# Hybrid decoder block on eight cores: loading stage by halves, token scales on VectorE, final norm by halves with the down projection four steps behind

**Profile.** How to read it: one execution, slowest core, us unless ns; L and a number is a source line. 1 busy time by engine, 2 the same in 40 slices (tenths; PEclk the granted TensorE clock), 3 DMA queues, 4 the chain that set the end, 5 groups by cost and what they waited for, 6 DMA issues and landing times.

```text
span 599.8 us, 8810 instructions; the slowest of 8 cores (584.7 to 599.8 us)
## 1 busy us (share of the span) xinstructions
PE 560.3 (93%) x3441; PEld 486.9 (81%) x3441; DVE 374.4 (62%) x610; ACT 280.8 (47%) x388; POOL 43.8 (7%) x93
## 2 busy tenths in 40 slices
PE   3968999999999999999899999999879999999994
PEld 2846769888778889788687788888879999999993
DVE  3767553424874548275949979982923377777774
ACT  5655652225531134076555682926503355444443
POOL 5150000000000000302000020002000000000000
PEclk9979899999999999999899999999979999999999
DMA  7734007413243315756632228995989999999900
GB/s 222 243 118 162 11 0 230 157 36 105 72 140 114 120 35 160 198 163 161 158 95 78 79 53 266 318 294 172 139 311 306 328 340 330 334 328 327 341 1 35
DMA packets 40094, 106.15 MB, mean 177 GB/s; under 512 B 9347, under 2 KB 14979, under 8 KB 40054
## 3 DMA queue, kind: packets, MB, share of 16 engines
q1 hardware_dynamic: 36662, 97.97, 49.8%
q0 software_dynamic: 3392, 7.62, 6.4%
HBM read 98.50 MB, written 0.52 MB: 165 GB/s over the span
## 4 chain that ended last, share of the span: by engine, by line
PE 73%; DMA 11%; DVE 7%; ACT 5%; issue 2%; SPq 0%; POOL 0%; DVEq 0%; ACTq 0%; POOLq 0%
PE ps L1413 27%; PE ps L1379 13%; PE ps L1380 13%; PE ps L1381 13%; DMA w_raw<-wts 5%; DMA x_T<-xT 2%; PE ps L1617 2%; DMA stack<-xc_lo 2%; DMA rest_i<-mixed 2%; PE ps L1612 1%; DVE conv L1140 1%; ACT w_hi L771 1%; DVE x_sq L1056 1%; DVE w_lo L1021 1%; ACT lw L940 1%
## 5 line engine op out<-in xcount | busy, mean ns | idle before, releaser
L1413 PEld LDWEIGHTS ps<-h,w_raw 128*128 128x128 f32 x768 | 89.2, 190 | 1.8
L1413 PE MATMUL ps<-h,w_raw 128*128 128x130 f32 x768 | 89.5, 274 | 0.0
L771 ACT ACTIVATE w_hi<-w_raw 128x1024 fp32r<-128x1024 f32 (+1 forms) x55 | 55.2, 1006 | 64.0 <-PE ps L1381 42.2
L1413 PEld LDWEIGHTS ps<-hw,w_raw 128*128 128x128 f32 x688 | 79.5, 190 | 2.2 <-DVE m_a L1239 0.7
L1413 PE MATMUL ps<-hw,w_raw 128*128 128x130 f32 x688 | 80.6, 275 | 0.7 <-DVE m_a L1239 0.5
L1021 DVE TENSOR_TENSOR w_lo<-w_raw,w_hi 128x1024 fp32r<-128x1024 f32 x47 | 57.3, 1224 | 34.9 <-ACT w_hi L771 34.8
L1379 PE MATMUL ps<-h,w_hi 128*128 128x512 f32 x176 | 71.1, 404 | 0.0
L1380 PE MATMUL ps<-h,w_hi 128*128 128x512 f32 x176 | 69.8, 397 | 0.0
L1381 PE MATMUL ps<-h,w_lo 128*128 128x512 f32 x176 | 69.5, 395 | 0.0
L1140 DVE SCALAR_TENSOR_TENSOR conv<-x_at,prm,conv 128x1023 f32<-128x1023 f32 (+2 forms) x33 | 42.3, 1282 | 4.9 <-ACT conv L862 4.1
L1379 PE MATMUL ps<-w_hi,h 128*128 128x512 f32 x72 | 30.6, 425 | 10.3 <-DVE w_lo L1021 10.3
(11 more groups left out here) (279 smaller groups left out, 1060.9 us busy)
## 6 DMA issues: line engine op xcount, KB each, us to landing
w_raw<-wts SPq DMA_DIRECT2D x158, 512.0 KB, 18.5
x_T<-xT SPq DMA_DIRECT2D x8, 513.0 KB, 15.6
w_raw<-xrow SPq DMA_DIRECT2D x7, 512.0 KB, 5.6
stack<-xc_hi POOLq DMA_DIRECT2D x16, 160.0 KB, 6.7
w_raw<-wts SPq DMA_DIRECT2D x11, 128.0 KB, 10.6
w_raw<-wts SPq DMA_DIRECT2D x32, 40.0 KB
stack<-xc_lo POOLq DMA_DIRECT2D x8, 160.0 KB, 8.6
rest_r<-mixed POOLq DMA_DIRECT2D x8, 160.0 KB, 3.8
```

Of the source, the lines that this page charges most:

```text
L771: fn(hi, raw(v), ACT.Copy).then_inc(w_rounded, 1)
L1413: return mm(ps[:, bank, 0:W], raw(u)[:, at:at + P], x_part, start=start, stop=stop)
```

**Timings so far.**

| | us |
|---|---|
| time, median of 3 runs | 601.59 (599.87 to 614.27) |
| time of the profiled execution | 601.58 |
| its span, slowest of 8 cores (core 1) | 599.8 |
| spans of the other cores | 584.7 to 594.5 |
| PE busy | 560.3 (93%) |
| DVE busy | 374.4 (62%) |
| ACT busy | 280.8 (47%) |
| PE busy in 0:15, 15:30, 30:45, 45:60 of core 1 | 4.67, 15.00, 10.08, 12.23 |
| granted clock in the same stretches | 1.00, 1.00, 0.77, 0.95 |
| PE busy and granted clock in 60:75, 75:90, 90:105 | 15.00 at 0.82, 14.06 at 1.00, 15.00 at 1.00 |
| PE busy in 590:600 | 1.89 |

**Computes.**

```python
h = rms_norm(x, attn_norm)
p = h @ w_in              # q | k | v | g | f_low | x_lru | lru_gate | gate_a | gate_b
gk = log_sigmoid(f_low @ gla_wf2 + gla_bf2) / 16
o = gla_chunked(q, k, v, gk)                  # S_t = diag(exp(gk_t)) S_{t-1} + k_t^T v_t ; o_t = q_t S_t
y_a = (rms_norm(o, gla_onorm) * silu(g)) @ gla_wo
xc = causal_dwconv(x_lru, lru_conv_w, lru_conv_b)
y_b = (rg_lru(xc, ...) * gelu(lru_gate)) @ lru_wo
x = x + (sigmoid(gate_a) * y_a + sigmoid(gate_b) * y_b) @ w_out
u = causal_dwconv(rms_norm(x, ffn_norm) @ ffn_wup, ffn_conv_w, ffn_conv_b)
u_gate, u_val = split(u, 2)
x = x + (gelu(u_gate) * u_val) @ ffn_wdown
return rms_norm(x, final_norm)
```

**Change tried.**

- Load order: the later part of feature tile x0 (tokens from 512) and the first half of K0 come ahead of their other parts; K2 and K3 are in the load order behind x7, K2 in a buffer that is free from the start (the place of `conv`). The splits of x0 and K0 are by the same parts.
- First keys: five key tiles instead of six for the first four feature tiles (`kf`); the sixth (index 5) joins the seventh in steps `p0` to `p7`. `xp10` runs for both halves (`xa`, `xb`) with `sum1` ahead of the last two feature tiles of the second and `sum0` behind it; the sums have bank 5, so the projection is scaled straight from PSUM and ScalarE's copies (`xe`) are gone. Two gate units (G0, G1) come between the gate matmuls, which alternate between two PSUM banks.
- Token scales by partition: instead of nine matmuls over the squares, a second mean and a second rsqrt, VectorE multiplies `x_rs` by the identity per tile and reduces along the free axis (`rscol`).
- Feed-forward: down projection four steps behind (FFN_LAG), with the down weights split for the same step and not one ahead.
- Final norm: the square by halves, the first when the first half's last matmul is done; gain multiplied on VectorE before the scale is known; the scale applied to one half on VectorE and to the other on ScalarE.

The core of the diff:

```diff
-LOAD_ORDER = "x0 K0 x1 x2 K1 x3 x4 xp10 x5 x6 x7"
-ACT_LOAD = "h0 w h1 q0 h2 w q1 h3 q2 h4 w h5 q3 h6 q4 h7 w q5 q6 q7 w"
-DVE_LOAD = "l0 w l1 l2 w a1 l3 a2 l4 w l5 a3 l6 a4 l7 w a5 a6 a7 w"
-
-
-PE_EARLY = """sum0 kr0 z0 kr1 z1 col z2 kr2 z3 kr3 z4 kr4 z5 kr5 z6 later s0 s1 p0 s2 s3 p1 s4 G0 p2 p3 s5 Q0 Q1 s6 Q2 Q3 KW0 KW1
-KW2 KW3 G1 G2"""
-ACT_EARLY = """xe1 consts seed1 xe0 f1 seed0 zabs0 zln0 gr0 f0 zabs1 zln1 gr1 zabs2 zln2 colseed zabs3 zln3 gr2 gr3 zabs4 zln4
-zabs5 gr4 zln5 zabs6 gr5 zln6 lr e0 e1 kr0 gr6 kr1 e2 e3 e4 kr2 kr3 e5 kr4 kr5 e6 kr6 w zwabs0 zwabs1 w"""
-DVE_EARLY = """ms1 wflo newton1 scale1 ms0 flo1 newton0 zmin0 gsub0 scale0 glo0 zmin1 flo0 gsub1 zmin2 colms glo1 gsub2 zmin3
-colnewton gsub3 glo2 glo3 zmin4 gsub4 zmin5 glo4 gsub5 glo5 zmin6 llo kt0 kt1 gsub6 glo6 klo0 kt2 klo1 klo2 kt3 kt4
-out klo3 kt5 klo4 klo5 out out kt6 klo6 out out out out out out w out out zwmin0 zwmin1 w"""
+LOAD_ORDER = "xb0 Ka0 K0 x0 x1 K1 x2 x3 x4 xp10 x5 x6 x7 K2 K3 wf0"
+ACT_LOAD = "hb0 w wa0 h0 h1 q0 w h2 q1 q2 h3 w h4 h5 q3 h6 q4 h7 q5 q6 q7 w w"
+DVE_LOAD = "lb0 wa0 w l0 l1 l2 w a1 a2 l3 w l4 l5 a3 l6 l7 a4 a5 a6 a7 w w"
+
+
+PE_EARLY = """kf0 kf1 kf2 kf3 xa0 xa1 xa2 xa3 xb0 xb1 xb2 sum1 xb3 sum0 kr0 kr1 kr2 z0 G0 z1 z2 G1 z3 kr3 z4 kr4 p0 p1 z5 z6 p2
+p3 later s0 s1 s2 p4 p5 p6 s3 s4 p7 s5 s6 G2 Q0 Q1 Q2 KW0 KW1 KW2 KW3 Q3"""
+ACT_EARLY = """consts seed1 seed0 f1 f0 zabs0 zln0 zabs1 zabs2 zln1 gr0 gr1 zabs3 zabs4 zln2 zln3 zln4 gr2 zabs5 gr3 zln5 zabs6
+gr4 gr5 zln6 lr e0 e1 e2 kr0 kr1 gr6 e3 e4 e5 kr2 kr3 kr4 kr5 e6 kr6 w w zwabs0 zwabs1"""
+DVE_EARLY = """ms1 wflo ms0 newton1 newton0 scale1 scale0 flo1 flo0 zmin0 out zmin1 gsub0 gsub1 out zmin2 glo0 glo1 rscol zmin3
+gsub2 zmin4 gsub3 gsub4 zmin5 glo2 gsub5 glo3 glo4 glo5 zmin6 llo kt0 kt1 kt2 gsub6 klo0 glo6 kt3 kt4 klo1 kt5
+klo2 klo3 out out kt6 klo4 out out out w out out out out zwmin0 klo5 w klo6 zwmin1"""
...
-FFN_LAG = 3
+FFN_LAG = 4
...
-WORK = [("xp", 10)] + [("K", n) for n in range(4)] + EARLY_A + [("X", n) for n in range(PRE)] + [("V", k) for k in range(KD)]
+EARLY_DONE = {("p", 6): [("K", 0), ("K", 1)], ("p", 7): [("K", 2), ("K", 3)]}
+WORK = [("xp", 10)] + [u for s in EARLY for u in EARLY_DONE.get(s, [s] if s in EARLY_A else [])] + [("X", n) for n in range(PRE)] + [("V", k) for k in range(KD)]
...
-EARLY_SLOTS = {"x7": (168992, 1), "split4": (193632, 4), "split4b": (197728, 4), "x_ms": (187488, 4.2), "conv": (62304, 4.4)}
-RAW_SLOTS = [("raw", None, NU)] * 3 + [(home, U["xp", 10] + after, X_END + 1) for home, (_, after) in EARLY_SLOTS.items()]
+EARLY_SLOTS = {"x7": (28672, 1), "split4": (53312, 4), "split4b": (57408, 4), "x_ms": (47168, 4.2)}
+RAW_SLOTS = [("raw", None, NU)] * 3 + [("conv", None, X_END + 1)] + [(home, U["xp", 10] + after, X_END + 1) for home, (_, after) in EARLY_SLOTS.items()]
...
-LOADS = [U[s] for s in LOAD_ORDER if s in U] + [U["K", 2], U["K", 3]]
+LOADS = [U[s] for s in LOAD_ORDER if s in U]
...
-            return taken_at(u) - (1.5 if u in SPLIT_NTH and u <= MAIN_U else 0)
+            return SPLIT_NTH[u] - 5 if u in SPLITS[:5] else taken_at(u)
...
+A_SUM = sum(s[0] in OWN_STEPS for s in EARLY[:EARLY.index(("p", 0))])
...
+K_FIRST = 5
+X_FIRST = [3, 4, 5, 6, 7, 0, 1, 2]
...
+        n = A_NTH[step] - A_SUM
+        return 5 if n < 0 else 6 + n % 2
...
+    X0 = {"late": slice(HALF, TW), "early": slice(0, HALF)}
+    K0 = {"first": slice(0, HALF), "second": slice(HALF, S)}
+
+    def z_bank(j):
+        return (j + 1) % 2
...
+                    cols = K0["second"] if (name, n) == ("K", 0) else slice(0, S)
+                    sp.dma_start(dst[:, cols], src[:, cols]).then_inc(loaded, 16)
+
+            for name, n in LOAD_ORDER:
+                if name == "xb":
+                    sp.dma_start(x_T[:, 0, X0["late"]], xT[0][:, X0["late"]]).then_inc(x0_late_loaded, 16)
+                elif name == "x":
+                    toks = X0["early"] if n == 0 else slice(0, TW)
+                    sp.dma_start(x_T[:, n, toks], xT[n][:, toks]).then_inc(x_loaded[n], 16)
+                elif name == "Ka":
+                    cols = K0["first"]
+                    sp.dma_start(w_raw[SLOT[U["K", 0]]][:, cols], wts[STREAM["K", 0]][:, cols]).then_inc(k0_first_loaded, 16)
+                elif name == "wf":
+                    sp.wait_ge(wf_zeroed, 1)
+                    for at in (0, 32, 64):
+                        sp.dma_start(wf[at:at + RANK + 1, :], wf2[:, :]).then_inc(wf_loaded, 16)
                 else:
-                    load(U[step])
-            sp.wait_ge(wf_zeroed, 1)
-            for at in (0, 32, 64):
-                sp.dma_start(wf[at:at + RANK + 1, :], wf2[:, :]).then_inc(wf_loaded, 16)
+                    load(U[name, n])
             for u in LOADS:
                 if WORK[u] not in LOAD_ORDER:
                     load(u)
             for half in range(2):
                 cols = slice(half * HALF, (half + 1) * HALF)
-                sp.wait_ge(y_scaled, half + 1)
+                sp.wait_ge(*((y_scaled, 1) if half else (y_gained, 3)))
...
-            for k in range(KD):
+            pool.wait_ge(x0_late_loaded, 16)
+            for k in range(1, KD):
                 pool.wait_ge(x_loaded[k], 16)
+            pool.wait_ge(x_added, KD - 1)
...
+                elif name == "wa":
+                    act.wait_ge(k0_first_loaded, 16)
+                    cols = K0["first"]
+                    fn(w_split[0][0][:, cols], w_raw[SLOT[U["K", 0]]][:, cols], ACT.Copy).then_inc(k0_first_rounded, 1)
+                elif name == "hb":
+                    act.wait_ge(x0_late_loaded, 16)
+                    toks = X0["late"]
+                    fn(h[:, 0, 0, toks], x_T[:, 0, toks], ACT.Identity, scale=col(A_NORM)).then_inc(xg_rounded, 1)
                 elif name == "h":
                     act.wait_ge(x_loaded[n], 16)
-                    fn(h[:, 0, n, :], x_T[:, n, :], ACT.Identity, scale=col(A_NORM + n)).then_inc(xg_rounded, 1)
+                    toks = X0["early"] if n == 0 else slice(0, TW)
+                    fn(h[:, 0, n, toks], x_T[:, n, toks], ACT.Identity, scale=col(A_NORM + n)).then_inc(xg_rounded, 1)
...
-                elif name == "xe":
-                    act.wait_ge(*((xl_done, 1) if n else (unit_done, U["xp", 10] + 1)))
-                    fn(xl[:, HALVES[n]], ps[:, n, :], ACT.Copy).then_inc(xl_stored, 1)
...
-                elif name == "colseed":
-                    rsqrt_seed(rs_col[:, :], col_ms[:, 0, :], "c")
...
-                    fn(tz[:, i, :], ps[:, 0, :], ACT.Abs).then_inc(z_abs, 1)
+                    fn(tz[:, i, :], ps[:, z_bank(n), :], ACT.Abs).then_inc(z_abs, 1)
...
-                if j >= 2:
-                    need(U["DN", j - 2], 1)
+                if 2 <= j < FT:
+                    need(U["DN", j - 2], 0)
             nc.scalar.preload_act_table_set("natural_log_exp_and_others")
-            act.wait_ge(unit_done, NU)
-            fn(y_sq[:, :], banks(6), ACT.Square, accum_out=yss[:, 0:1]).then_inc(y_squared, 1)
+            for half in range(2):
+                act.wait_ge(*((unit_done, NU) if half else (y_first_done, 1)))
+                fn(x2_sq[:, 4 * half:4 * half + 4, 0:P], ps[:, 6 + half, :].rearrange("p (a b) -> p a b", b=P), ACT.Square,
+                   accum_out=yss[:, 4 * half:4 * half + 1]).then_inc(y_squared, 1)
             rsqrt_seed(yss[:, 2:3], yss[:, 1:2], "y")
+            act.wait_ge(rs_ready["y"], 1)
+            act.wait_ge(y_gained, 2)
+            fn(y_sq[:, HALF:], y_sq[:, HALF:], ACT.Identity, scale=yss[:, 2:3]).then_inc(y_scaled, 1)
...
-            dve.wait_ge(x_added, KD - 1)
-            nc.vector.tensor_copy(xs_h[:, :].rearrange("p (a b) -> p a b", b=HALO), halos(x_sum[:, W0:W0 + HALO])).then_inc(xs_copied, 1)
...
-                    mean_square(x_ms[:, HALVES[n]], ps[:, n, :], D, "x")
+                    mean_square(x_ms[:, HALVES[n]], ps[:, 5, :], D, "x")
...
-                    dve.wait_ge(xl_stored, nth_half(n))
+                    dve.wait_ge(*((xl_done, 1) if n else (unit_done, U["xp", 10] + 1)))
                     dve.wait_ge(rs_ready["x"], nth_half(n))
-                    tt(xl[:, HALVES[n]], xl[:, HALVES[n]], x_rs[:, HALVES[n]], ALU.mult).then_inc(xl_scaled, 1)
+                    tt(xl[:, HALVES[n]], ps[:, n, :], x_rs[:, HALVES[n]], ALU.mult).then_inc(xl_scaled, 1)
...
-                elif name == "colms":
-                    dve.wait_ge(col_total, 1)
-                    mean_square(col_ms[:, 0, :], ps[:, 1, 0:PRE + 2], D, "c")
-                elif name == "colnewton":
-                    dve.wait_ge(ms_ready["c"], 1)
-                    newton(rs_col[:, :], col_ms[:, 0, :], col_ms[:, 1, :], "c")
+                elif name == "rscol":
+
+                    dve.wait_ge(rs_ready["x"], 2)
+                    own = L0 + P * (PRE - 1)
+                    tt(diag[:, 1:PRE, :], x_rs[:, P - L0:own - L0 + P - L0].rearrange("p (i t) -> p i t", t=P),
```

(159 more changed lines are left out.)

72 lines of the change are left out of this document (33 added, 39 removed).

**Outcome.** Run time went down by 1.6%.

The changed kernel takes 590.9 us (median of 4 runs, 590.55 to 591.96). Its ratio to the kernel before is 0.9839, 95% interval 0.9807 to 0.9872, so it is 1.6% faster, 9.7 us. The profiled execution took 590.55 us; its slowest core, core 1, has a span of 588.8 us (before 599.8), the others 570.0 to 588.4.

What follows compares the result with a forecast made beforehand. TensorE was taken to bound the kernel, the gain being its idle and slow-clock time in the first 110 us and at the end. Terms 1 + 5 + 0.5 + 2.5 = 9 us off 601.6 gave 592.5 us, range 587 to 599.

Steps and rivals of the forecast that it cites:

- start: First matmul: half tiles bring it from 10.33 to about 8.5 us, most lost again as short waits; net 1 us.
- sum of squares: Third key weight gets a free buffer, additions go ahead: TensorE's 4.92 us idle and half the clock loss go; 5 us.
- scales: Token-scale chain: scaling from PSUM and both halves together save 2 us, a new wait costs about 2; net 0 to 1.
- end: Fourth lag step covers the 1.58 us hidden-tile wait; halved square and two-engine scaling save about 1 us; net 2.5 us.
- The wait for the low-rank rows: Second half of the scale chain: a wait of 2.0 us, then another slow stretch up to about 65 us.
- a new wait of about 2 us before the suffix sums: Scale chain: the extra VectorE reduction and seven ScalarE log chains leave this wait, against 2 us saved.
- The transfer waited for a buffer: Loading stage: the third key weight landed only at 34.6 us for this reason; ScalarE stood 5.11 us, TensorE idled 4.92.
- The additions go ahead: Sum of squares: with the free buffer and both projection halves before the sums, part of the 5 us gain.
- another core might take the place of the slowest: Loading stage: the slowest core idled more than others; part of its gain shows only if no other core replaces it.
- The way to a slower kernel: Loading stage: delayed token tiles starve five-tile rounds, clock drops, some 4 us net loss, 605 us; slower by over 2%: 0.03.

**Why the prediction was right in its sum and wrong in its shares.**

The prediction added 1 us (start), 5 (sum of squares), 0.5 (scales) and 2.5 (end), 9 us in all, for 592.5 us (its terms give 592.6). Measured were 590.9 us, by the ratio 9.7 less than before. That the sum came out is luck: the scales gave several times their share, and in its place the start gave nothing in the time, the end a little less than forecast, and the stretch behind the loading stage, which had no term, took 1.1 us in the mean of the cores and 3.6 on the slowest. In the mean the sum of squares also gave less than its 5 us. By "the X stage" is meant the work behind the loading stage, which begins at 104.0 us before and at 96.2 after.

**Main cause.** TensorE no longer stands idle while the token scales and the low-rank rows are made. Both halves of the tokens are scaled together, so that the last rows are ready 13.5 us after the first sum and not 17.3, and two more blocks of key matmuls lie in front of the first gate matmul and cover this time; TensorE stays busy and at full clock. From the first sum to the X stage it takes 59.3 us instead of 65.8. Moving just these blocks, with one unit of another product, back behind the first two gate matmuls, with everything else of the change kept, brought waits of 5.6 us on every core, matmuls of 0.63 us instead of 0.40 behind them, and 599.4 us, 0.5% below the kernel before: all of the loading stage's gain in the mean was given up, as the X stage began at 106.8 us, before at 104.0 and in the change at 96.2. So the order is needed. It is not shown to be enough, as the blocks were never put in front of the gates in the kernel before.

**Scales, forecast 0 to 1 us: the step that failed.** From the first sum of squares to the X stage the mean of the cores fell from 65.8 to 59.3 us, 6.5 us. On the slowest core it was 9.0 us. Three parts of the kernel before are gone, 2 us each, and make 6.1 of the 6.5. The nine column matmuls over the squares took 2.1 us of TensorE; the prediction did not price them at all. Put back alone they made the stretch from the first sum to the X stage 2.4 us longer, and the kernel took 593.3 us, which the noise does not tell from the change (ratio 0.9856 beside 0.9839, intervals overlapping). The wait for the low-rank rows was 2.0 us on every core; the prediction had it. The slow clock behind that wait cost 7 to 13 matmuls on each core, 10 in the mean, 0.20 us each, about 2.0 us; the prediction named this stretch and gave it no gain. Before, the granted clock of one typical core (core 3) was 0.80 in 45:60 us, after 1.00. The full-clock spacing there is 0.23 us between starts and the slow one 0.43; the Trainium skill, page "TensorE: Matmul & The Clock Gate", section "Wait — 56ns, not 53.3ns?", gives 215.7 and 426.7 ns for 512 columns at 2.4 and 1.2 GHz. The trace agrees for the slow one and is some 0.015 us above for the fast one. Against these gains the prediction set a new wait of about 2 us before the suffix sums. It did not come: that wait was 0.9 us before and 0.9 after. So the term was mis-sized at 0.5 us where the runs show 6.5.

**Sum of squares, forecast 5 us on the slowest core, less on the others.** On the slowest core the size was about right: its wait of 4.92 us for the additions went, and from the first matmul to the first sum it gained 4.5 us (30.5 to 26.0). The slow clock behind the wait made the next stretch, to the first gate matmul, 11.6 us there and 9.7 to 9.8 on the others; the prediction counted half of it. On the eight cores that wait was 1.6, 4.9, 1.1, 0, 0, 0.7, 0.7 and 0 us, 1.1 in the mean, and the first sum moved by 1.4 us, 0.9 of it from the first matmul. The wait goes from core to core: in two other traces with the old loading stage it was 2.0 and 2.3 us in the mean and 5.8 and 5.4 on the slowest core. The slowest core, which is what the time measures, was 8.9 to 9.1 us behind the mean of the cores in these three traces and 4.5 to 7.1 in the five with the new loading stage. That the lost wait is what closed this gap is argued from that and was not tested.

The reason given was only half right. "The transfer waited for a buffer" is true (it was issued at 24.4 us on that core), but with the free buffer alone the kernel before took 603.0 us beside 601.9: the issue, behind the three small transfers of the forget gate's weights, took 10.45 us, and ScalarE began the weight's split at 32.9 us in the mean, before at 31.3. In the changed kernel, with the free buffer and the issue ahead of those three, and with this split put back in front of the last additions, it began at 29.3 us, and no core waited over 0.2 us for the additions. "The additions go ahead" was not needed: that same kernel took 588.3 us. The move even cost something, since the two splits then stand in front of the mean squares and the second sum waits for these, 1.7 us on four of eight cores. That the place in the issue order is what matters is read from these runs together; the order of the small transfers was not changed by itself.

**Start, forecast 2 us at the first matmul and 1 kept.** The first matmul came 0.9 us earlier in the mean (11.14 to 10.22), and 0.7 us later on the slowest core, as arrivals differ by as much from core to core and from run to run (10.3 to 12.3 us in the one trace before). With the tiles whole again it stood at 11.22, the X stage 0.9 us later, and the kernel took 588.7 us, no slower than the change. The term is 0.9 us in the trace and nothing that can be measured in the time.

**End, forecast 2.5 us.** The mechanism was right and the size a little high: 1.35 us from the covered wait and 0.5 from the final norm, 1.9 in the trace. Done alone it took 0.36% off, 2.2 us. The final norm gave 0.5 and not 1: from the last matmul's end to the first scaling it is still 2.2 us on core 1 (before 2.5), a chain of small steps behind the second square.

**The slowest core.** The prediction warned that another core might take the place of the slowest. In the profiled executions none had to: core 1 stayed it, with 11.0 us less. It gained 12.8 us up to the X stage and lost 3.6 us between there and the first up projection (361.5 to 365.2), where its waits for weights grew from 5.0 to 7.5 us. In the mean of the cores that stretch grew by 1.1 us (357.1 to 358.2), with 4.4 us of waits for these weights instead of 3.3; the other traces have 357.1 and 357.2 with the old loading stage and 356.6 to 358.5 with the new. That the cores meet in the memory's bandwidth there is argued from these numbers and was not tested. The way to a slower kernel that the prediction named, starved five-tile rounds, did show, though not as a loss in the time: two cores waited 1.9 and 1.0 us for token tiles, and the first of them needed 30.2 us from the first matmul to the first sum where most need 25.5 to 26.5. In three of the four other traces with the new loading stage the slowest core is one with such a wait, of 2.3 to 2.7 us, so this is where a further change would look first.

**What to carry to other kernels.**

Where a chain of small steps on other engines leads to TensorE's next work, put independent matmuls in front of that work, as many as the chain is long: the wait and the slow clock behind it go together, and here 2.0 us of idle time brought about 2.0 us of slow matmuls. Read a wait on all cores, and in more than one execution, before pricing it: the wait of 4.9 us on the slowest core was 1.1 us in the mean, yet some core had one of that size in each of three traces, and that core was the slowest. A wait of 2 us on every core counts in full, with the slow clock behind it. And list matmuls that a change deletes, however narrow: nine with one column each were 2.1 us.

**What the runs showed of the hardware.**

- The issue of a load stood 10.45 us in SyncE's queue although it waited for no semaphore (core 3 of the kernel before with the free buffer). In the changed kernel with the third key weight's split moved forward, core 2, the three small `wf` issues at that place took 10.58 us in all, and the two large ones just ahead of them 1.17 us; in the changed kernel itself the three took 5.8 to 9.6 us on the eight cores. A free buffer brought nothing without an early place in the issue order.
- The granted clock fell to its 1.2 GHz level after 2.1 us of one-column matmuls and 2.00 us of idle time (kernel before, every core), and after 5.06 us of idle time (gate matmuls early). It stayed at 1.00 after a single wait of 1.67 us between wide matmuls (changed kernel, core 3), and after the same one-column matmuls with no wait behind them (column matmuls put back, core 3). The Trainium skill, page "TensorE: Matmul & The Clock Gate", section "HAM oscillation — how this bites in real kernels", describes a kernel in which waits between tiles make the next tile run at the low rate; the trace of the run with the gate matmuls early agrees, with 0.63 us for a matmul behind its 5.06 us wait.
- A column matmul of float32 over 128 x 128 left two records of 0.25 us that start 0.12 us apart; nine of them took 2.1 us for nine columns in all.
